# Storing the input projection's weights as contiguous 1 MiB tiles and x as contiguous halves

### What is the reference?

```python
h = layer_norm(x)
z = h @ w_in + b_in            # w_in: 2048 x 13344
na_q, na_k, na_v, g_q, g_k, g_v, g_out, gk_f, gk_b, gate_a, gate_b = split(z)
y_a = neighbourhood_attention(na_q, na_k, na_v) @ w_proj_a
y_b = (rms(gated_linear_attention(g_q, g_k, g_v, gk_f, gk_b)) * silu(g_out)) @ w_proj_b
h = layer_norm(ALPHA * h + (sigmoid(gate_a) * y_a + sigmoid(gate_b) * y_b) @ w_out)
ple = (p @ w_ple) * sigmoid(h @ w_ple_gate)
y_c = peer(h, peer_wq, ...)    # picks 128 rows of peer_u and of peer_v for each token
out = layer_norm(ALPHA * h + y_c + ple)
```

### What does the change do?

Both changes are to how inputs lie in memory and to the source side of DMAs. The number of DMAs, their order, their waits, their destinations and their bytes are as before.

The host cuts w_in into the 104 tiles and stores them one after the other, each as 128 partitions of 2048 float32. For a narrow matrix the two rows of a partition are put side by side, as they lie in the slot. The 32 low-rank columns, which the kernel reads from w_rank, are left out. `source` then returns tile `IN_AT[m] + k` for all nine matrices.

x is stored as four blocks, one for each half, of 128 tokens with 1024 columns.

```diff
+IN_COLS = {"gq": C_GQ, "nq": C_NQ, "gk": C_GK, "nk": C_NK, "nv": C_NV, "gg": C_GG, "ga": C_GA, "gb": C_GB, "gv": C_GV}
+IN_AT = {m: sum(TILES_OF[n] for n in list(IN_COLS)[:i]) for i, m in enumerate(IN_COLS)}
...
             def source(m, k):
 
-                wide = {"gg": C_GG, "ga": C_GA, "gb": C_GB, "gv": C_GV}
-                narrow = {"gq": C_GQ, "nq": C_NQ, "gk": C_GK, "nk": C_NK, "nv": C_NV}
                 whole = {"pa": w_proj_a, "pb": w_proj_b, "wo": w_out, "wq": peer_wq, "pg": w_ple_gate, "ple": w_ple}
-                s = slot(AT[m, k])
-                if m in wide:
-                    return s, w_in[k * P:(k + 1) * P, wide[m]:wide[m] + D]
-                if m in narrow:
-                    src = w_in[2 * k * P:2 * (k + 1) * P, narrow[m]:narrow[m] + D // 2]
-                    return s.rearrange("p (c n) -> p c n", c=2), src.rearrange("(c p) n -> p c n", p=P)
                 if m in whole:
-                    return s, whole[m][k * P:(k + 1) * P, :]
+                    return slot(AT[m, k]), whole[m][k * P:(k + 1) * P, :]
+                if m in IN_AT:
+                    return slot(AT[m, k]), w_in[IN_AT[m] + k]
...
                     sp.dma_start(xn[:, a:a + D // 2],
-                                 x_in[tt][:, half * (D // 2):(half + 1) * (D // 2)]).then_inc(x_landed[2 * tt + half], 16)
+                                 x_in[2 * tt + half]).then_inc(x_landed[2 * tt + half], 16)
...
-    return {"vectors": vectors, "folded": folded, "w_in": w,
+    tiles = []
+    for m, at in IN_COLS.items():
+        rows = D // TILES_OF[m] // P
+        cols = D // rows
+        tiles.append(w[:, at:at + cols].reshape(TILES_OF[m], rows, P, cols).transpose(0, 2, 1, 3).reshape(-1, P, D))
+    return {"vectors": vectors, "folded": folded, "w_in": np.concatenate(tiles),
...
-    return {"x_in": x[order].reshape(BLOCKS, P, D),
+    return {"x_in": x[order].reshape(BLOCKS, P, 2, D // 2).transpose(0, 2, 1, 3).reshape(2 * BLOCKS, P, D // 2),
```

### What does the profiler show before the change?

How to read it: one execution, slowest core, us unless ns; L and a number is a source line. 1 busy time by engine, 2 the same in 40 slices (tenths; PEclk the granted TensorE clock), 3 DMA queues, 4 the chain that set the end, 5 groups by cost and what they waited for, 6 DMA issues and landing times.

```text
span 802.2 us, 6530 instructions; the slowest of 8 cores (790.2 to 802.2 us)
## 1 busy us (share of the span) xinstructions
PE 536.2 (67%) x2876; PEld 252.3 (31%) x2876; DVE 146.5 (18%) x245; ACT 64.4 (8%) x114; POOL 95.8 (12%) x72
## 2 busy tenths in 40 slices
PE   2899998678999999779776666764521000156664
PEld 2436664345967667556410001101000000000000
DVE  3122000003012001001000001006204997500001
ACT  1244110000002011011000001001000000000000
POOL 0000000000000000000000000000113888332300
PEclk9969999987668888788665555657555555555555
DMA  8999999999998999999999999999997999999995
GB/s 235 314 330 327 334 334 334 338 336 337 335 318 255 313 332 339 332 331 341 339 339 339 336 346 336 342 335 337 339 341 256 313 344 339 339 337 340 340 337 174
DMA packets 41755, 259.99 MB, mean 324 GB/s; under 512 B 4256, under 2 KB 4384, under 8 KB 15744
## 3 DMA queue, kind: packets, MB, share of 16 engines
q1 hardware_dynamic: 32176, 190.81, 71.5%
q0 software_dynamic: 9552, 68.78, 25.3%
HBM read 259.31 MB, written 0.26 MB: 324 GB/s over the span
## 4 chain that ended last, share of the span: by engine, by line
DMA 55%; PE 33%; POOL 4%; ACT 3%; DVE 2%; issue 1%; SPq 0%; POOLq 0%; DVEq 0%; ACTq 0%
PE psum L389 32%; DMA weight_ring<-peer_v,expert_index 13%; DMA weight_ring<-w_in 12%; DMA weight_ring<-peer_wq 7%; DMA weight_ring<-w_out 6%; DMA weight_ring<-w_ple 5%; POOL weight_ring L381 4%; DMA weight_ring<-w_ple_gate 3%; DMA weight_ring<-w_proj_b 3%; DMA weight_ring<-peer_u,expert_index 3%; DMA weight_ring<-w_proj_a 2%; DMA x_normed<-x_in 1%; DVE weight_ring L1172 1%; PE psum L405 1%; DVE decay_logs L930 1%
## 5 line engine op out<-in xcount | busy, mean ns | idle before, releaser
L389 PE MATMUL psum<-h_features,weight_ring 128*128 128x160 f32 (+2 forms) x800 | 162.3, 371 | 14.4 <-DMA weight_ring<-w_in 14.3
L389 PEld LDWEIGHTS psum<-h_features,weight_ring 128*128 128x128 f32 (+1 forms) x800 | 145.0, 220 | 45.4 <-DMA weight_ring<-w_in 23.8
L389 PE MATMUL psum<-weight_ring,expert_weight_sel 128*32 128x512 f32 x256 | 61.9, 1060 | 121.5 <-DVE expert_weight_sel L1165 85.4
L389 PE MATMUL psum<-weight_ring,transposed_a 128*32 128x512 f32 x384 | 76.0, 894 | 50.2 <-DMA weight_ring<-w_ple_gate 32.4
L381 POOL DMA_INDIRECT weight_ring<-peer_u,expert_index x32 | 57.3, 1789 | 354.1 <-PE psum L389 344.5
L389 PE MATMUL psum<-weight_ring,h_features 128*32 128x512 f32 (+1 forms) x640 | 75.7, 593 | 9.0 <-DMA weight_ring<-w_in 9.0
L1172 DVE SCALAR_TENSOR_TENSOR weight_ring<-weight_ring,x_normed 128x2048 f32<-128x2048 f32 x32 | 72.0, 2288 | 9.7 <-DMA weight_ring<-peer_u,expert_index 9.5
L389 PEld LDWEIGHTS psum<-weight_ring,expert_weight_sel 128*32 128x32 f32 x256 | 6.5, 140 | 176.9 <-issue 89.8
L389 PEld LDWEIGHTS psum<-weight_ring,transposed_a 128*32 128x32 f32 x384 | 10.1, 132 | 106.0 <-DMA weight_ring<-w_ple_gate 53.0
L381 POOL DMA_INDIRECT weight_ring<-peer_v,expert_index x32 | 36.0, 1125 | 60.7 <-PE psum L389 49.6
L389 PE MATMUL psum<-weight_ring,transposed_b 128*32 128x512 f32 x128 | 29.5, 1022 | 16.9 <-DMA weight_ring<-w_out 16.2
(11 more groups left out here) (172 smaller groups left out, 268.6 us busy)
## 6 DMA issues: line engine op xcount, KB each, us to landing
weight_ring<-w_in SPq DMA_DIRECT2D x104, 1024.0 KB, 21.8
weight_ring<-w_proj_b SPq DMA_DIRECT2D x16, 1024.0 KB, 25.1
weight_ring<-w_out SPq DMA_DIRECT2D x16, 1024.0 KB, 25.8
weight_ring<-peer_wq SPq DMA_DIRECT2D x16, 1024.0 KB, 25.8
weight_ring<-w_ple_gate SPq DMA_DIRECT2D x16, 1024.0 KB, 27.5
weight_ring<-w_proj_a SPq DMA_DIRECT2D x8, 1024.0 KB, 19.7
x_normed<-x_in SPq DMA_DIRECT2D x4, 512.0 KB, 9.1
weight_ring<-w_ple SPq DMA_DIRECT2D x2, 1024.0 KB, 41.9
```

Of the source, the lines that this page charges most:

```text
L389: return pe.matmul(dst, lhs, rhs, start=start, stop=stop, skip_group_check=True)
```

### How long did it take before?

| | |
|---|---|
| device time, median of 3 runs | 806.57 us (805.74 to 807.26) |
| profiled execution, span of the slowest core (core 0) | 802.2 us |
| spans of the 8 cores | 790.2 to 802.2 us |
| bytes moved by DMA on core 0 | 259.99 MB, mean 324 GB/s |
| busy: PE, VectorE, POOL, ScalarE | 536.2, 146.5, 95.8, 64.4 us |
| w_in tiles: DMAs, median time from issue to landing | 104, 21.8 us |
| x halves: DMAs, median time from issue to landing | 4, 9.1 us |

### What happened to the run time?

Run time stayed within half a per cent, down by 0.46%.

The changed kernel takes 801.81 us (median of 12 runs, 798.53 to 804.65), the kernel before 805.68 beside it (12 runs, 803.13 to 809.96). The ratio is 0.9954, with a 95% interval from 0.9938 to 0.9970: 3.9 us less by the medians. The forecast was 802.5, in a range from 799.0 to 806.6.

What follows compares the result with a forecast made beforehand. The kernel was taken to be bound by DMA streaming weights at about 339 GB/s, with PE leading from 198 to 323 us. Terms −3.1 − 1.0 = −4.1 us gave 802.2 − 4.1 + 4.4 = 802.5 us, range 799.0 to 806.6.

Steps and rivals of the forecast that it cites:

- Narrow tiles: gq, nq, gk, nk, nv tiles of w_in: 128 packets instead of 256 save 0.13 us each; −3.1 and −1.0 us.
- Wide tiles: gg, ga, gb, gv tiles of w_in: pieces are 8 KB already, so blocks bring 0 us.
- the bound of 2.3: Gain end for faster w_in reading at 339 GB/s, 10 to 198 and 270 to 360 us: 2.3 us beyond the sum.
- two tests: Wide tiles: gathers at 342 against unbroken matrices at 339 GB/s; packet prices needing 87.3 of 88 us from 110 to 198.
- x, 0: x at the start keeps 512 packets of 4 KB: 0 us; bounds 4.8 us gained, 1 us lost.
- nk's tiles: The 8 nk tiles fall into PE's stretch from 198 us; their 1.0 us becomes waiting for a free slot: 0.
- The sum: Whole kernel: −3.1 − 1.0 = −4.1 us, giving 802.5 us.
- The 4.4 us between span and time: Profiled span of 802.2 us lies 4.4 under the runs' median of 806.57; held constant in the sum.
- No change: Rival, about 806 us: opening slow not for its 4 KB pieces, or lead lost where PE leads; chance 0.15.
- Slower: Rival, 808.5 us: PE waits less and is held below full clock over both its long stretches; chance 0.08.
- the argument against it: Against Slower: core 7, clock 0.81 from 120 to 140 us, is at 1.00 from 230 to 270 us.
- More: Rival, 798.5 us: 4.1 + 2.3 for wide tiles and opening, a third of x's bound, 8 us; chance 0.15.

Runs made afterwards that it cites:

- first group: Four kernels (narrow tiles in scattered 8 KB pieces, blocks in 4 KB pieces, later tiles in 4 KB, x alone) beside the kernel before, on one chip; that kernel: 795.32 us.
- the cut of the later tiles: Changed kernel with the 74 tiles after w_in read as 256 pieces of 4 KB out of unbroken blocks; 797.07 us, ratio 1.0025 to the kernel before.
- the even pitch with 4 KB pieces: Kernel before with w_in's row pitch 53,504 bytes instead of 53,376, pieces still 4 and 8 KB and scattered; 796.02 us, ratio 0.9968.
- third group: Wide tiles alone, changed kernel, narrow tiles in scattered 8 KB pieces at 53,504-byte pitch, and 16 KB pieces, beside the kernel before on one chip; that kernel: 809.42 us.
- the even pitch with 8 KB pieces: Kernel before with narrow tiles in scattered 8 KB pieces and row pitch 53,504 bytes, wide tiles and x as before; 802.05 us, ratio 0.9910.
- PE out of the way: Kernel before and changed kernel, both with part of gk, nk and nv multiplications left out, loads unchanged; 797.36 us (ratio 0.9985) and 791.65 us (0.9906).
- Pairs of tiles: Changed kernel, but from w_proj_b's fourth tile one DMA fills two neighbouring ring slots in 16 KB pieces (31 pairs); 795.22 us, ratio 0.9840 to the kernel before.

### Why was the prediction right, point by point?

**Narrow tiles, −3.1 us before 198 us and −1.0 after.** Right in kind: the packets, the rate from 30 to 60 us and the early start of PE's stretch are there, and the narrow tiles alone bring 3.9 us in the first group. The packets say 40 such tiles (5120 / 128), so 3.9 us are 0.10 us a tile where the forecast had 0.13. And that price was one number for two things. One is the cut into twice as many pieces: 0.07 to 0.08 us in blocks, shown by the cut of the later tiles, and 0.10 among scattered pieces. The other is how 4 KB pieces lay in memory before, 0.08 us by the table above. That it is their start 128 bytes off in every other row fits two times (the even pitch with 4 KB pieces, and with 8 KB pieces) and, over eight cores, half of the rate that blocks win (331 of 327 to 334); what the other half is, is open.

**Wide tiles, 0.** Mis-sized. The rates from 110 to 198 us stayed, as the forecast said, yet the wide tiles alone brought 3.3 us in the third group, over the bound of 2.3. The other 4.1 us of that group's 7.3 are like the 3.9 of the narrow tiles in the first group; no run of the third changes them alone at the old pitch. The forecast put this term at 0 by two tests, and neither could carry it. The comparison of 342 GB/s for gathers with 339 for blocks was no test of w_in's wide rows: the gathered rows have no row pitch of 53,376 bytes. The second left 0.7 of 88 us over; shared out to the 23 wide tiles in that stretch and carried to all 64, that is an estimate of some 2 us, so it could not tell nothing from what was found. That the rows' uneven starts cost it fits the even pitch with 8 KB pieces, where wide tiles stay scattered and the time is that of blocks. That the tables lie at other places in memory in each of these kernels is a rival that no run excludes. Where on the way the 3.3 us are won is open, as no profile of the kernel before was taken in that group.

**x, 0.** Right: ratio 0.9994, with halves that land a little earlier.

**nk's tiles, 0 through PE's stretch.** Not shown. The gain with PE out of the way, 5.7 us, and with PE as it is, 5.6, are the same within what these runs can tell, where the step wanted a difference of 1.0.

**The sum.** 4.1 us forecast, 3.9 measured in the first comparison; 5.6 and 7.3 us in the two others. The ratios 0.9954, 0.9932 and 0.9915 have intervals that overlap, between 0.9938 and 0.9945. That the first one met the sum so closely is in part luck: the sum lacked the wide tiles' gain and took nothing for nk's tiles, and elsewhere the same change brought more. The 4.4 us between span and time did not stay constant: the profiled execution of the changed kernel has 804.65 us at a span of 802.6, so 2.0 us lie around it. Since the sum was made from the median of the runs, this drops out.

**The rivals.** *No change* is out in all three comparisons. The rule of the Trainium skill's page "DMA: Bandwidth & Descriptors", section "Specifications", that 512 B are enough for line rate, does not hold here to the last per cent: 332 against 340 GB/s for 4 KB and 8 KB pieces, both in blocks. *Slower* named a core with the low clock in both stretches; cores 6 and 7 of the first profile after are such cores, and they end 8 and 5 us after core 0. That the early slow clock did not bring the late one, the argument against it, thus fails in this execution. How often it came is not known, since one execution of the twelve has a profile; the median is lower all the same. *More* has the size of the third group, in part by the wide tiles, and not by x.

### What carries over to other kernels?

Where DMA leads, count the pieces: a source that gives each partition one run of 8 KB instead of two of 4 KB was worth 0.07 to 0.08 us per MiB when all lay in one block, and 0.10 when the runs were scattered. Size is not all: an even row pitch with pieces as they were brought 2.4 us (with a wide interval), and wide tiles moved into blocks with their 8 KB pieces unchanged 3.3. A host that may arrange the weights should look at both. x's new layout, which leaves its pieces at 4 KB, brought nothing. And two single profiles can differ by a core's clock more than by the change, and core 0's rate can differ from the mean of the eight; compare runs beside each other, and all cores, before reading a gain into a span.

### What did the runs show that was not expected?

Pairs of tiles were tried for 2 us and gave 6.9. Of the changed kernel and of the kernel with pairs, in the same group, the tables of stretches of core 0:

```profile
440.00:560.00 120.00, 77.58 (x352) 12.84 (x348) 16.10 (x63) 8.28 (x14) 0.00 (x0) 0.57 1.00 335
560.00:600.00 40.00, 16.27 (x72) 1.83 (x72) 4.30 (x12) 2.25 (x3) 6.64 (x7) 0.50 0.93 322
600.00:640.00 40.00, 3.11 (x16) 0.20 (x8) 33.61 (x31) 0.00 (x0) 27.57 (x16) 0.50 0.85 278
```

```profile
440.00:560.00 120.00, 73.10 (x372) 15.87 (x364) 16.34 (x64) 8.62 (x14) 0.00 (x0) 0.66 1.00 343
560.00:600.00 40.00, 16.70 (x80) 2.60 (x80) 6.76 (x14) 1.91 (x3) 8.51 (x9) 0.63 0.99 335
600.00:640.00 40.00, 0.00 (x0) 0.00 (x0) 36.96 (x36) 0.21 (x1) 34.12 (x16) 0.50 0.99 340
```

From 440 to 560 us 343 GB/s stand against 335 (342 against 337 as means of the eight cores, 338 and 339 in the group's two others), as the expectation for pieces of 16 KB had it. The larger part is the dip from 600 to 640 us, 278 GB/s against 340, (340 − 278) × 40 / 340 = 7.3 us of transfer: slice 31 of the earlier trace rows. The chains of waits at this place, the changed kernel first:

```profile
563.01 41.17 DMA weight_ring<-w_ple
...
606.32 0.70 DVE residual L1149
...
607.77 2.31 DVE weight_ring L1170 x2
```

```profile
561.97 33.17 DMA weight_ring<-w_late
...
597.29 0.70 DVE residual L1175
...
598.74 2.31 DVE weight_ring L1196 x2
```

VectorE does not begin on the 32 gathered tiles of peer_u (2.3 us each) before it has dealt with w_ple, the last tile in SP's queue, and POOL's gathers are by then in flight beside it. In the changed kernel that tile takes 41.17 us to come, with pairs 33.17 (41.0 to 42.2 and 32.2 to 34.2 over the eight cores), and VectorE begins at 598.74 us instead of 607.77. While it waits, the ring is full of gathered rows that nobody reads, and DMA idles. The counts of the two queues on core 0 from 570 to 580 us (packets, MB, share of 16 engines), the changed kernel first, show how they share the engines:

```profile
q1 hardware_dynamic: 263, 1.90, 57.2%
q0 software_dynamic: 189, 1.41, 41.4%
```

```profile
q1 hardware_dynamic: 170, 2.07, 55.7%
q0 software_dynamic: 167, 1.24, 41.6%
```

With pairs, SP's queue (q1) moves 170 packets beside 167 of POOL's gathers (q0), and its packets are larger. The same page of the Trainium skill, section "Queues, rings and completion order", says that a DMA engine goes round its queues packet by packet. The counts with pairs agree; in those of the changed kernel, where the gathers only begin in this stretch, SP's queue is ahead in packets too. From 570 to 600 us SP's queue moves 3.80 MB with pairs and 3.03 without. w_ple's own two tiles come in 8 KB pieces in both kernels, so what goes faster is the pairs ahead of them. The shares are not all of it: in the changed kernel SP's queue moves only 0.34 MB from 590 to 600 us, while the engines are busy 77%, and w_ple still lands at 604. What holds these last pieces is open. It may be, untested, that w_ple moved ahead in the stream wins the dip back without pairs.

The kernel before itself ran from 795.32 to 809.42 us in the three groups, and the gain grew with its time in the third: 7.3 us at 809.42. With the old narrow tiles, the eight cores' mean from 30 to 60 us is 326 GB/s in the first group (x alone) and 319 in the third (wide tiles alone), so scattered 4 KB pieces came slower there; core 0 alone, 325 and 324, does not show it. Blocks came slower too, 336 against 342, and why is open.
